# Another placing plan for the fills between latent-attention units, halved modulation fills, and another order of ring pieces

**Profiler page.** One profiled execution on the slowest core, in us unless ns is written; L12 is line 12 of the kernel. 1 busy time (PEld: TensorE's weight loads), 2 busy tenths in 40 slices (PEclk: granted clock), 3 DMA queues, 4 the chain that ended last, 5 costly groups with the idle time before them and its releaser, 6 DMA issues.

```text
span 1323.8 us, 22766 instructions; the slowest of 8 cores (1317.5 to 1323.8 us)
## 1 busy us (share of the span) xinstructions
PE 1212.9 (92%) x8394; PEld 604.6 (46%) x8394; DVE 562.5 (42%) x875; ACT 637.6 (48%) x907; POOL 196.8 (15%) x173
## 2 busy tenths in 40 slices
PE   0479789888899999999899999999999999999997
PEld 0233456566566643333344444444444444444445
DVE  4176662645510134444422224654444443443357
ACT  1267788888899327776422224762013003102333
POOL 3000254410046020100433321010000000000000
PEclk9789799999999999999899999999999999999999
DMA  9992845130284214110552435187041214000015
GB/s 167 217 144 43 151 133 113 65 55 13 33 115 95 33 16 42 17 13 1 95 54 28 43 49 159 65 127 122 8 64 32 32 17 80 1 1 0 1 64 191
DMA packets 97514, 89.28 MB, mean 67 GB/s; under 512 B 37200, under 2 KB 83072, under 8 KB 97280
## 3 DMA queue, kind: packets, MB, share of 16 engines
q0 software_dynamic: 72640, 51.03, 28.7%
q1 hardware_dynamic: 24768, 36.81, 8.9%
HBM read 127.02 MB, written 8.41 MB: 102 GB/s over the span
## 4 chain that ended last, share of the span: by engine, by line
PE 79%; DVE 8%; issue 5%; DMA 3%; ACT 3%; another core or an unknown queue 1%; DVEq 0%; POOL 0%; ACTq 0%; SPq 0%; POOLq 0%
PE psb L964 17%; PE psb L983 16%; PE psb L903 6%; PE psb L675 5%; PE psb L911 4%; PE psb L785 4%; PE psb L936 4%; PE psb L459 2%; DMA arena<-xo 2%; PE psb L841 2%; PE psb L877 2%; DVE arena L1568 2%; PE psb L907 2%; PE psb L695 2%; PE psb L835 1%
## 5 line engine op out<-in xcount | busy, mean ns | idle before, releaser
L1186 ACT ACTIVATE arena<-psb 128x1024 bf16<-128x1024 f32 (+1 forms) x288 | 259.0, 1031 | 27.7 <-PE psb L675 16.8
L983 PE MATMUL psb<-arena 128*128 128x512 bf16 (+1 forms) x1088 | 222.5, 366 | 1.1 <-ACT arena L1287 1.1
L964 PE MATMUL psb<-arena 128*128 128x512 bf16 x1024 | 221.8, 379 | 0.0
L1287 ACT ACTIVATE arena<-psb 128x512 f32<-128x512 f32 x128 | 76.4, 597 | 300.6 <-PE psb L964 298.9
L675 PE MATMUL psb<-arena 128*128 128x512 bf16 (+3 forms) x640 | 177.1, 353 | 4.1
L983 PEld LDWEIGHTS psb<-arena 128*128 128x128 bf16 x1088 | 106.4, 98 | 116.4 <-issue 1.6
L964 PEld LDWEIGHTS psb<-arena 128*128 128x128 bf16 x1024 | 100.2, 98 | 120.8
L1760 DVE SCALAR_TENSOR_TENSOR arena<-psb,arena 128x512 f32<-128x512 f32 (+1 forms) x136 | 97.8, 719 | 111.3 <-PE psb L983 111.3
L1749 DVE TENSOR_TENSOR arena<-arena 128x512 bf16<-128x512 f32 x128 | 88.6, 692 | 130.1 <-ACT arena L1287 130.1
L695 PEld LDWEIGHTS psb<-arena 128*128 128x128 bf16 x2176 | 100.6, 98 | 54.8 <-issue 6.6
L695 PE MATMUL psb<-arena 128*128 128x65 bf16 x2176 | 113.2, 194 | 0.5 <-ACT arena L1186 0.5
(11 more groups left out here) (162 smaller groups left out, 1340.5 us busy)
## 6 DMA issues: line engine op xcount, KB each, us to landing
arena<-w_ff POOLq DMA_DIRECT2D x16, 1024.0 KB, 14.6
arena<-ada_w POOLq DMA_DIRECT2D x12, 1024.0 KB, 12.6
arena<-xo SPq DMA_DIRECT2D x16, 512.0 KB, 4.5
arena<-xo SPq DMA_DIRECT2D x4, 2048.0 KB, 8.3
out<-arena SPq DMA_DIRECT2D x12, 512.0 KB, 3.2
arena<-xo POOLq DMA_DIRECT2D x4, 1024.0 KB, 35.6
arena<-xs POOLq DMA_DIRECT2D x4, 1024.0 KB, 26.8
arena<-xs SPq DMA_DIRECT2D x8, 512.0 KB, 4.5
```

Source lines behind the costliest of these rows:

```text
L964: ins = mm(PS(ti % 4)[:, :], lhsT=w[:, kc, 128 * fl:128 * fl + 128], rhs=h2[:, kc, cols(g)], start=kc == 0, stop=kc == 7)
L983: ins = mm(PS(pb)[:, 0:w], lhsT=piece_view(i, [4, 1024])[:, kl % 4, 128 * m:128 * m + 128], rhs=u_[:, kl, c0:c0 + w], start=kl == 0, stop= ...
L1186: fn(out=dst, in_=src, func=AF.Exp, scale=SC_MLA).then_inc(*lat_exp.mark(k))
L1287: fn(out=rl_[ti % 2], in_=PS(ti % 4)[:, :], func=AF.Relu).then_inc(*ffn_act.mark(("relu", ti)))
```

**Timings so far.**

| what | before |
|---|---|
| time, median of 3 runs | 1325.41 us (1324.06 to 1325.79) |
| profiled execution's own time | 1325.69 us |
| its span, slowest core (core 3) | 1323.8 us; the cores have 1317.5 to 1323.8 us |
| TensorE busy over the span | 1212.9 us, 92% |
| ScalarE busy | 637.6 us, 48% |
| VectorE busy | 562.5 us, 42% |
| mean granted TensorE clock, core 3 | 0.978 |
| latent attention's exponentials (L1186), first and last start | 154.4 and 436.7 us |

**Computes.**

```python
mod = jax.nn.silu(c) @ ada_w[l] + ada_b[l]  # (B,6D)
sh1, sc1, ga1, sh2, sc2, ga2 = jnp.split(mod, 6, axis=-1)
h = modulate(rmsnorm(x, ln_mix_g[l]), sh1, sc1)
proj = h @ w_in[l]
q_lat, kv_lat, k_rope, q_s, k_s, v_s, gl_a, gl_b = jnp.split(proj, bounds, axis=-1)
y_mla = mla_attention(q_lat, kv_lat, k_rope, positions, ...)   # 8 heads, causal, latent q and kv
y_swa = swa_attention(q_s, k_s, v_s, positions, ...)           # sliding window of 128
merged = g_a * (y_mla @ w_o_mla[l]) + g_b * (y_swa @ w_o_swa[l])
x = x + ga1[:, None, :] * (merged @ w_o[l])
h = modulate(rmsnorm(x, ln_mlp_g[l]), sh2, sc2)
u = jnp.square(jax.nn.relu(h @ w_ff1[l]))
x = x + ga2[:, None, :] * (u @ w_ff2[l])

def mla_attention(q_lat, kv_lat, k_rope_raw, pos, g_q, g_kv, w_uq, w_ukv):
    q = rmsnorm(q_lat, g_q) @ w_uq        # per head: 64 plain columns, 32 turned by the position
    kv = rmsnorm(kv_lat, g_kv) @ w_ukv    # per head: 64 key columns, 64 value columns
    s = (q_nope @ k_nope.T + q_pe @ k_pe.T) * scale
    return softmax(where(causal, s, -inf)) @ v
```

**Patch.**

`latent_plan` gets other costs and other conditions for placing a fill. The model's exponential of a full unit starts 0.3 us after its scores instead of 0.1, and takes 0.34 us plus 0.0006 us a column instead of 0.075 plus 0.00086. VectorE begins a fill 0.25 us after TensorE, and a bank is free 0.15 us after VectorE. A fill may be put where its bank comes free within 0.6 us; before, bank and VectorE both had to be free within 0.3 us. A modulation fill (32 blocks of one column, 4 outputs of 8 each) becomes two fills of 16, each with its own VectorE addition. They are allowed from fixed units on, and stand behind the projections when `spare` says that those have little room. The loads of the ring come in another order: the key and value weights of the window stage are the third piece instead of the tenth, and stay in slot 2; the modulation pieces share slots 0 and 1. Amounts of matmul, exponential and copy work are the same, but for eight more additions of 128x2 on VectorE.

```diff
-    adas = [(begin[(h, 3)] + LAG, ("ada", 4 + h)) for h in range(8)]
+    adas = [((50, 60, 120, 135, 190, 205, 240, 250)[h], ("ada", 4 + h, jj)) for h in range(8) for jj in range(2)]
...
+    def spare(k):
+        if not builds:
+            return 99
+        need = builds[0][0]
+        return begin[(2 * need[0], need[1])] - k - 2.2 * sum(1 for x in builds if x[0] == need)
+
+    def score_cost(k):
+        return sum(0.00042 * x[2] + (0.056 if x[4] is not None else 0.0) for x in units[k][4])
...
         vec.append((pe, ("fill", use, bank)))
-        dve = max(dve, pe) + dc
-        free[bank] = dve
+        dve = max(dve, pe + 0.25) + dc
+        free[bank] = dve + 0.15
...
-            w = sum(x[2] for x in units[k][4])
             if k >= 3:
-                pe = max(pe, exp_end[k - 3])
-            pe += 0.00043 * w + 0.06 * sum(1 for x in units[k][4] if x[4] is not None)
-            act = max(act, pe + 0.1) + 0.075 + 0.00086 * w
+                pe = max(pe, exp_end[k - 3] + 0.1)
+            pe += score_cost(k)
+            act = max(act, pe + 0.3) + 0.34 + 0.0006 * sum(x[2] for x in units[k][4])
...
-            pe = max(pe, exp_end[k - LAG]) + 0.00026 * sum(x[2] for x in u)
+            pe = max(pe, exp_end[k - LAG] + 0.1) + 0.00024 * sum(x[2] for x in u) + 0.03
             if last:
                 vec.append((pe, ("y", h, c)))
-                dve = max(dve, pe) + 0.7
-                free[e] = dve
+                dve = max(dve, pe + 0.25) + 0.75
+                free[e] = dve + 0.15
                 if e == 1:
-                    turns.append((dve, ("T", h // 2, c)))
+                    turns.append((dve + 0.15, ("T", h // 2, c)))
...
-            nxt = exp_end[k] - 0.75 if k < NU else pe + 2.0
+            nxt = exp_end[k] - score_cost(k + 1) - 0.4 if k < NU - 1 else pe + 2.0
...
-            if turns and turns[0][0] <= pe + 0.2:
+            if turns and turns[0][0] <= pe:
...
-            elif adas and adas[0][0] <= k:
-                pc, dc, use = 0.8, 0.2, adas[0][1]
+            elif adas and adas[0][0] <= k and spare(k) > 4:
+                pc, dc, use = 0.42, 0.1, adas[0][1]
                 src = adas
             elif builds and units[m][0] // 2 + 1 >= builds[0][0][0]:
                 pc, dc, use = builds[0][1:]
                 src = builds
+            elif adas and adas[0][0] <= k:
+                pc, dc, use = 0.42, 0.1, adas[0][1]
+                src = adas
...
-            if pc > nxt - pe or max(free[bank], dve) > pe + 0.3 or rest < 2 or pc + dc > rest:
+            if pc > nxt - pe or free[bank] > pe + 0.6 or rest < 2 or pc + dc - 0.4 > 0.9 * rest:
...
-        RING_FF = [FF0 % 3, 3, 4, 5, 6, (FF0 + 1) % 3, (FF0 + 2) % 3]
-        slot_of = [i % 3 if i < FF0 else RING_FF[(i - FF0) % 7] for i in range(len(pieces))]
+        RING_LATENT = [0, 1, 2, 0, 1, 0, 1, 0, 1, 0, 1]
+        RING_MIX = [0, 2, 1]
+        RING_FF = [2, 3, 4, 5, 6, 1, 0]
+        slot_of = RING_LATENT + [RING_MIX[(i - 11) % 3] if i < FF0 else RING_FF[(i - FF0) % 7] for i in range(11, len(pieces))]
...
-            def ada_cols(i, w, pb):
-                for jj in range(4):
+            def ada_cols(i, w, pb, blocks=range(4)):
+                for jj in blocks:
...
-                    ins = tt(out=modT[:, 4 * i:4 * i + 4], in0=PS(pb)[:, 4 * i:4 * i + 4], in1=adab[:, 4 * i:4 * i + 4], op=ALU.add)
+                    two = slice(4 * use[1] + 2 * use[2], 4 * use[1] + 2 * use[2] + 2)
+                    ins = tt(out=modT[:, two], in0=PS(pb)[:, two], in1=adab[:, two], op=ALU.add)
...
-                    if use[0] == "ada":
-                        ring_load(PI_ADA[use[1]] + 3)
+                    if use[0] == "ada" and use[2] == 1:
+                        ring_load(use[1] - 1)
```

More of the change, by code:

```diff
@@ L385, in add_piece, with ada_piece @@
             return len(pieces) - 1
-        PI_ADA = [None] * 4 + [add_piece([([8, 512], 0, kc_src(adaw_d, 512 * i, 512 * i + 512))]) for i in range(4, 12)]
-        PI_QS = [add_piece([([8, 512], 0, kc_src(win_d, 448, 960))]), None]
+        def ada_piece(i):
+            return add_piece([([8, 512], 0, kc_src(adaw_d, 512 * i, 512 * i + 512))])
+        PI_ADA = [None] * 4 + [ada_piece(4), ada_piece(5)]
         PI_KV = add_piece([([8, 256], 0, kc_src(win_d, 1472, 1728))])
-        PI_QS[1] = add_piece([([8, 512], 0, kc_src(win_d, 960, 1472))])
+        PI_ADA += [ada_piece(i) for i in range(6, 12)]
+        PI_QS = [add_piece([([8, 512], 0, kc_src(win_d, 448 + 512 * i, 960 + 512 * i))]) for i in range(2)]
         PI_MA = [add_piece([([8, 128], 0, kc_src(win_d, 1728 + 128 * m, 1728 + 128 * m + 128)),
@@ L714, in fill @@
                 if kind == "ada":
-                    i = use[1]
+                    _, i, jj = use
                     pe.wait_ge(*loaded(PI_ADA[i]))
-                    ins = ada_cols(i, piece_view(PI_ADA[i], [8, 512]), pb)
+                    ins = ada_cols(i, piece_view(PI_ADA[i], [8, 512]), pb, (2 * jj, 2 * jj + 1))
                 elif kind == "K":
@@ L1600, in vector_program @@
                     fill_out(what[1], what[2])
-            dve.wait_ge(*lat_dve.at(("ada", 11)))
+            dve.wait_ge(*lat_dve.at(("ada", 11, 1)))
             stt(out=gm2, in0=modT[:, 32:40], scalar=1.0, in1=g2T, op0=ALU.add, op1=ALU.mult).then_inc(*lat_dve.mark("gm2"))
@@ L1809, in released @@
                 if i in PI_ADA:
-                    pool.wait_ge(*lat_fill.at(("ada", PI_ADA.index(i))))
+                    pool.wait_ge(*lat_fill.at(("ada", PI_ADA.index(i), 1)))
                 elif i == PI_QS[0]:
```

**Predicted.** Latent attention was taken as bound by TensorE and ScalarE together. Savings of 3.6 us (halved modulation fills), 1 us (clock) and 1 us (spacing) sum to 5.6 of 1325.4 us, so about 1320 us, range 1312 to 1327 us.

**After the run.** The changed kernel takes 1310.43 us (median) against 1324.81 us for the kernel before. The profiled execution took 1309.32 us; the spans of its cores go from 1299.1 to 1307.3 us.

The account below looks back on a forecast made before the run.

Parts of the forecast that it names:

- the new spacing: In latent attention, projections placed farther apart still wait for their bank, so only 1 us more is saved.
- All that the change can win in this stage: In latent attention, the gain is at most ScalarE's idle time on scores, 23.8 us, and not all of it.
- A half holds TensorE about 0.47 us: In latent attention, half a modulation fill occupies TensorE about 0.47 us, and ScalarE's queue covers more of that.
- 0.6 us saved on each of the other six, 3.6 us: Of eight modulation pieces in latent attention, all but the two last save 0.6 us each when halved, 3.6 us.
- the 1.93 us of idle time: In latent attention, ScalarE stands idle 1.93 us after a whole modulation fill, taken as the clearest loss.
- shorter gaps might spare about 1 us: Around a modulation fill in latent attention the granted clock fell to 0.83; shorter gaps might spare about 1 us.
- The way to the other side: In latent attention, late projections forced in a row idle ScalarE some 2 us per block: 1329 us; chance of slower 0.18.

**Why the prediction was wrong.**

The prediction had the place right: all the time came out of latent attention, from ScalarE's idle time in front of its exponentials, and nothing behind that stage moved (886.0 us behind the last exponential before, 885.7 after). It was wrong on what brings the gain, and so on the size: 5.6 us foretold, 14.4 measured.

**The main cause is where the projections now stand, and the prediction gave it 1 us.** The step that failed is "the projections still wait for their bank ... so I give the new spacing only 1 us more". That they still wait was right: TensorE's waits for VectorE in the stage went only from 22.9 to 18.6 us. That the new places are therefore worth little was not. The two added latencies, 0.25 us before VectorE begins and 0.15 us until the bank counts as free, move most next projections to a later unit, and so the average from one in 2.2 units to one in 3.4. With those two numbers as the only edit the kernel took 1301.57 us against 1327.20 (0.9796). A rule of at least three units between projections, with no latency in the model at all, gave 1307.21 us (0.9842). Taking the two numbers out of the change left 1322.40 us (0.9965).

How this works is seen in the kernel before (core 5), where stretches with projections and without them take turns:

```profile
core 5: us, PE busy (x) PEld busy (x) DVE busy (x) ACT busy (x) POOL busy (x), PEclk, DMA share, GB/s
155.00:215.00 60.00, 52.71 (x687) 35.01 (x686) 32.57 (x57) 50.92 (x56) 29.24 (x17) 0.97 0.60 140
215.00:235.00 20.00, 18.59 (x284) 13.20 (x283) 4.45 (x11) 19.84 (x24) 13.75 (x8) 1.00 0.53 114
235.00:285.00 50.00, 43.40 (x587) 29.19 (x586) 29.48 (x48) 42.04 (x47) 16.45 (x11) 1.00 0.26 62
...
365.00:435.00 70.00, 65.90 (x938) 45.22 (x936) 7.95 (x22) 69.67 (x80) 36.80 (x27) 1.00 0.67 112
```

In the dense stretches ScalarE is busy for 50.92 of 60 and 42.04 of 50 us; in the free ones for 19.84 of 20 and 69.67 of 70, with some TensorE time unused beside it. A projection delays the scores a little. TensorE runs up to three units of scores ahead of ScalarE, and that covers one delay; a projection that follows before TensorE has caught up makes ScalarE run dry. The free stretches can't pay that back, since ScalarE is full there. Spread out, the same work fits in. The same core with only the two latencies added:

```profile
core 5: us, PE busy (x) PEld busy (x) DVE busy (x) ACT busy (x) POOL busy (x), PEclk, DMA share, GB/s
155.00:215.00 60.00, 57.69 (x837) 39.76 (x834) 29.70 (x52) 59.30 (x67) 37.27 (x22) 1.00 0.71 158
...
235.00:285.00 50.00, 47.84 (x707) 33.02 (x704) 25.25 (x44) 48.69 (x57) 6.94 (x6) 1.00 0.30 50
```

In the first 60 us 67 exponentials run instead of 56, and ScalarE is busy for 59.30 us with nearly as many VectorE operations (52 against 57). The Trainium skill's page "Perfetto Trace Analysis", section "Optimization Strategy", says that where the most-contended engine changes over time, interleaving those regimes may help. This trace agrees: before, TensorE was the busier engine in the dense stretches (52.71 us to ScalarE's 50.92) and ScalarE in the free ones (69.67 to 65.90), and the spreading went with the 25.6 us of that run.

Laid beside the plans, the traces show which places cost. The table gives ScalarE's idle time in front of the exponentials that follow each fill, up to four units or to the next fill, in us over the stage, as means over the cores; in brackets the number of places.

| place of the fill | before | two latencies alone | three-unit rule alone | whole change |
|---|---|---|---|---|
| a projection, one or two units behind another fill | 17.4 (57) | 3.2 (51) | 2.4 (8) | 4.4 (31) |
| a projection, three or more units behind | 0.1 (12) | 0.4 (21) | 0.8 (56) | 2.2 (39) |
| a modulation fill and another fill behind one unit | 6.1 (3) | none | 6.1 (6) | 0.8 (2) |
| two projections forced together | none | none | 3.3 (1) | 3.8 (1) |

Before, TensorE waits about as long for the bank of a near projection (0.23 us on average) as for that of a far one (0.21 us), but only the near ones cost ScalarE anything: so the wait alone isn't the loss. With the two latencies 51 projections are still near, but wait only 0.05 us and cost 0.06 us each instead of 0.30: so the distance alone isn't it either. The two numbers change both, and how the 25.6 us divide between wider spacing and banks that are free in time is not isolated.

**"All that the change can win in this stage is ScalarE's idle time on scores, ... 23.8 us ..., and not all of it" was too low a bound.** The whole change stayed below it, but the two latencies alone won 25.6 us, with TensorE doing all the fills. Two things were missed. TensorE had room for them in the free stretches: the last projection moved from unit 201 to 242. And a gap costs more than its length: an exponential that starts alone takes 1.02 us and two in a row 1.94, so one that follows directly costs 0.92. Before, ScalarE waited for TensorE's scores some 50 times on a core; with the latencies alone it did so some 15 times. Thirty-five gaps fewer at 0.10 us make about 3.5 us on top of the 20.2 us of idle time (25.4 to 5.2), of the 25.3 us by which the stage shrank. The Trainium skill's page "ScalarE: Activation LUTs", section "What ACT_TABLE_LOAD costs", says that back-to-back activations overlap by about 93 ns; the 0.10 us here agree.

**"A half holds TensorE about 0.47 us" was nearly right, and "0.6 us saved on each of the other six, 3.6 us" was not.** A half took 0.54 us. Halves alone, in the old plan, gave 1330.17 us against 1327.20, a ratio of 1.0013 within 0.9987 to 1.0039: two halves behind one unit are the old block with one bank hand-over more, and ScalarE stood idle for 2.10 us behind them. With the latencies added they made no difference that can be told (0.9816 with them, 0.9796 without). The prediction laid the 1.93 us of idle time to the modulation fill. In the kernel before (core 3) a projection stands right behind that fill, in the same bank and ahead of the same scores:

```profile
200.40 0.94 PE L437 MATMUL psb<-arena 128*128 128x1 bf16 x32 [0.54 <-DVE arena L1559]
...
201.75 0.38 PE L725 MATMUL psb<-arena 128*128 128x128 bf16 x4 [0.42 <-DVE arena L1562]
```

Only the three of the eight modulation fills that share their unit with a projection cost much, about 2 us each. With the two latencies alone the same fill, still whole, stands by itself (core 3), waits for no bank, and ScalarE runs on for 9.10 us without a gap:

```profile
191.80 9.10 ACT L1186 ACTIVATE arena<-psb 128x1024 bf16<-128x1024 f32 x10
192.76 0.94 PE L437 MATMUL psb<-arena 128*128 128x1 bf16 x32
194.23 0.39 PE L725 MATMUL psb<-arena 128*128 128x128 bf16 x4
```

The block wasn't too long; it stood too close to a projection.

**"shorter gaps might spare about 1 us" of the clock was not isolated.** In the kernel before (core 5) the granted clock is 0.97 from 155 to 215 us and 1.00 in the free stretches. With the latencies alone, and whole modulation pieces, it is 1.00 there. The clock doesn't carry the gain: with the two latencies taken out of the change it was 1.00 on six of the eight cores from 160 to 425 us and 0.99 on the other two, and the stage still took 280.6 us. What a dip costs alone no run shows.

**The way to the other side, projections forced in a row that idle ScalarE for some 2 us each, is real, and hides inside the gain.** The change's plan runs late for the last pair and forces two projections together at unit 233. On core 6 of the changed kernel, TensorE's and VectorE's part and the exponential behind them:

```profile
367.71 0.59 PE L746 MATMUL psb<-arena 128*128 128x512 bf16 x2 [0.96 <-DVE arena L1608]
...
368.41 1.39 DVE L1590 CAST arena<-psb 64x512 bf16<-64x512 f32 x2 [0.84 <-PE psb L746]
...
369.95 1.01 PE L746 MATMUL psb<-arena 128*128 128x512 bf16 x2 [1.64 <-DVE arena L1590]
...
372.18 1.02 ACT L1201 ACTIVATE arena<-psb 128x1024 bf16<-128x1024 f32 x1 [4.13 <-PE psb L695]
```

The second projection waits 1.64 us for VectorE's copy of the first, and ScalarE loses 4.13 us for the two, close to the 2 us for each that were foretold; over the cores it is 3.2 to 4.1 us. With whole modulation pieces nothing is forced, and the stage of the changed kernel is 3.0 us shorter (267.5 to 264.5).

**What the prediction didn't see at all is that the rest of the change costs time.** With the latencies and the halves only, the kernel took 1300.08 us (0.9816); with the other costs, conditions and the ring order added as well, 1310.43 us (0.9886). ScalarE's idle time is 6.1 us there and 12.6 us in the whole change, and the pair forced at unit 233 is 3.8 us of that difference. The rest goes with more bank waits (7.9 us against 18.6), as one would expect of a condition that lets a fill stand up to 0.6 us before its bank is free; but that condition was not run alone, nor were the other costs or the ring order, so which of them costs what, and which makes the plan run late, stays open.

**What to carry to other kernels.**

When an engine is fed through a short queue, look at how densely the side work stands in its feeder's order, and whether its buffer is free by then, not only at how long each piece is: the same fills cost 25 us of idle ScalarE with the projections at one in 2.2 units and 5 us at one in 3.4. Read the busy share by stretch; a stretch at 85% beside one at 100% says that work may be moved from one to the other. And where a change is a bundle, run its smallest part alone: here two numbers gave more than the whole.

**What the hardware showed that was not expected.**

A gap before an exponential costs its length and about 0.10 us more, since two in a row take 1.94 us and one alone 1.02. For the 35 gaps that two numbers in the plan removed from this stage, that came to some 3.5 us.

A bank that is handed from TensorE to VectorE and back is dear. Two halves of a modulation fill that share a unit, in the kernel with halves alone (core 5):

```profile
201.49 0.54 PE L437 MATMUL psb<-arena 128*128 128x1 bf16 x16 [0.40 <-DVE arena L1568]
202.13 0.16 DVE L1562 TENSOR_TENSOR arena<-psb,arena 128x2 f32<-128x2 f32 x1 [0.90 <-PE psb L437]
...
202.44 0.54 PE L437 MATMUL psb<-arena 128*128 128x1 bf16 x16 [0.41 <-DVE arena L1562]
```

The first half ends at 202.03 us (201.49 + 0.54) and the second begins at 202.44, with a VectorE operation of 0.16 us in between: 0.41 us, of which 0.25 us are neither engine's work. The Trainium skill's page "PSUM — Partial Sum Buffer", section "Terms", says that no two engines may be on one bank in the same partitions at once. That is why the hand-over can't be skipped, and the 0.25 us are what it cost in this pair.
